# The second score product of prompt attention on the other 64 partitions of TensorE

## The chip, the cores and the metric

The kernel runs on one core of a Trainium2 chip. The metric is the device time of one execution in microseconds (us); the time before is the median of three runs.

## The reference

One inference step of a decoder trunk with two layers, for one prompt of 512 tokens and eight samples of one token that share the weights. Each layer has a token-mixer block, a cross-attention and a SwiGLU feed-forward. The mixer block holds a native sparse attention with three branches (compressed, selected and sliding-window keys). This case is about the prompt's side of that attention:

```
N_HEADS, N_KV, HD = 8, 2, 64          (4 heads share one group of keys and values)
logits_c = (q . ck) * scale + bias      compressed keys, at most 31 per query tile
logit_s  = (q . k_sel) * scale + bias   selected blocks of 64 keys
logit_w  = (q . k_win) * scale + bias   window of 512 keys
p = softmax(mask(logit)) of each branch on its own
o = g0 * (p_c . cv) + g1 * (p_s . v_sel) + g2 * (p_w . v_win)
```

With 512 tokens there are eight blocks of 64 and 16 may be selected, so for the prompt every block is selected, and the window of 512 covers all earlier keys as well. Selected and window branch therefore both are causal attention over all 512 positions, with keys of their own (`k_sel`, `k_win`).

## The kernel before, in words

Activations stand transposed: the width of the model lies on the 128 partitions and the 520 tokens (512 of the prompt, 8 samples) on the free axis. `z[:, u, :]` holds the outputs of the input projection in tiles of 128 columns. In the tiles 0 to 3 lies query head i of key group 0 on the partitions 0 to 63 and head i of group 1 on the partitions 64 to 127; tile `Z_K + 2` holds the keys of the selected branch and tile `Z_K + 4` those of the window, again group 0 on the lower and group 1 on the upper half.

A layer runs as a row of blocks. All engines meet at the end of a block before any of them starts the next. Three of them matter here, once in each of the two layers:

- The block that ends with line 934 prepares the operands; among other things VectorE scales the queries in `z` in place (L923).
- The **compression block** (lines 960 to 1009). VectorE and ScalarE copy compression inputs side by side (`side_by_side`, L958, four copies each), TensorE spreads a norm factor (L966), which VectorE copies (L996), and then multiplies all of it with the compression weights (L971). After that product VectorE and ScalarE finish the compressed keys `ck` and values `cv` (L984 to L1009).
- The **attention block** (lines 1053 to 1239), with 32 steps: for each i of the four heads of a group, for each group g, for each tile t of 128 queries. Step n works on head i + 4g, and its queries see `w = (t + 1) * 128` keys, so that w goes 128, 256, 384, 512, and again.

In the attention block each engine has its order written out by hand. TensorE starts with `score(0)` and two quarters of a gate unit, and then does for each step n: `turn(n)` transposes the probabilities of step n (L1094, L1095), `score(n + 1)` makes the logits of the next step (L1082 to L1084), `gate` does a quarter of a gate projection (L1122: eight products with 260 columns), `values(n)` multiplies the transposed probabilities with the values (L1108, L1111), and `gate` does another quarter. The gate quarters are work of a later stage that is put here to fill TensorE. VectorE does for each step: copy the window half of the transposed probabilities (L1178), `read` the logits out of PSUM with bias and maximum (L1155 to L1160), take a half gate unit (L1199), `normalise` (L1165 to L1173), and keep the output (L1183). ScalarE does the other copy (L1226), the exponentials (L1218, L1219) and the gate's tanh (L1238).

The lines that the change touches are in `score`. The query tile is the stationary operand, the keys are the moving one, and both are the 64 partitions of group g:

```
q = z[r, i, t * P:(t + 1) * P]                                   # r: the 64 partitions of group g
e.matmul(pg[:, 0, 0, 0:w], q, z[r, Z_K + 2, 0:w], ...)           # L1082, selected branch
e.matmul(pg[:, 0, 1, 0:w], q, z[r, Z_K + 4, 0:w], ...)           # L1083, window branch
e.matmul(pa[0][:, 2 * P:2 * P + nc_], q, ck[r, 0:nc_], ...)      # L1084, compressed; signals `logit`
```

The three outputs lie in three different PSUM banks. A product of 32-bit floats becomes two instruction pairs, a weight load and a matmul each: below, the passes of L1082 are called A1 and A2, those of L1083 B1 and B2, those of L1084 C1 and C2. TensorE takes them in the order A1, A2, B1, B2, C1, C2.

Of the kernel before, what the change touches and what calls it, by code (L numbers as in the profile page):

```python
# [8 lines left out]
F32 = mybir.dt.float32  # L9
# [7 lines left out]
P = 128  # L17
D_MODEL = 1024
KC = D_MODEL // P
SEQ = 512  # L20
# [8 lines left out]
N_HEADS, N_KV, HD = 8, 2, 64  # L29
HPG = N_HEADS // N_KV  # L30
# [87 lines left out]
def build(nc, A, O):  # L118
# [5 lines left out]
    def sem(name):  # L124
        s = owner[-1].enter_context(nc.semaphore(name))
        sems.append(s)
        return s
# [19 lines left out]
    def sb(scope, name, shape, dt=F32):  # L147

        seen[name] = seen.get(name, 0) + 1
        if seen[name] > 1:  # L150
            name = f"{name}_{seen[name]}"
        return scope.enter_context(nc.sbuf_tensor(name, shape, dt))

    with stack:
# [4 lines left out]
        act_lo_at = (nc.sbuf_base + 31) // 32 * 32  # L159
        act_lo = sb(stack, "act_lo", [P, KC, TOK], F32R)  # L160
        act_f = nc.alloc_sbuf_tensor_at("act_f", [P, KC, TOK], F32, offset=act_hi_at)
        room = nc.alloc_sbuf_tensor_at("room", [P, KC, TOK], F32, offset=act_lo_at)
        w_raw = sb(stack, "w_raw", [P, RING, KC * P])
        w_hi_at = (nc.sbuf_base + 31) // 32 * 32
        w_hi = sb(stack, "w_hi", [P, 2, KC * P], F32R)
# [13 lines left out]
        pg = stack.enter_context(nc.psum_tensor("pg", [P, 2, 2, 512], F32))  # L179
# [597 lines left out]
        for L in range(DEPTH):  # L777
          with phase_semaphores():
# [5 lines left out]
            z, oac, u_c, us_c, w1, w2, b2row, cbias, gateT, k_new, nat_new, q_blk = (S[n] for n in (  # L784
                "z", "oac", "u_c", "us_c", "w1", "w2", "b2row", "cbias", "gateT", "k_new", "nat_new", "q_blk"))
            Z_K, Z_A, Z_C = 4, 10, 16
# [151 lines left out]
            with phase_semaphores(), ExitStack() as outer:  # L938
              with ExitStack() as scope:
                ck = sb(outer, "ck", [P, NCH])  # L940
                cv = sb(outer, "cv", [NCH, P])
                pairs = sb(scope, "pairs", [P, 8, 4, NCH])
                first = sb(scope, "first", [P, 2, NCH + 1])
                second = sb(scope, "second", [P, 2, NCH + 1])
                thp = sb(scope, "thp", [P, 2, NCH])
                pr_used, comp, half2, pre, thd, hid = (sem(n) for n in (
                    "pr_used", "comp", "half2", "pre", "thd", "hid"))
                cmp2, ck_ready, cv_ready = (sem(n) for n in ("cmp2", "ck_ready", "cv_ready"))
                rn_bc = sem("rn_bc")
                N0 = S["norm0"]  # L950

                def side_by_side(e, kv):

                    for q in range(2):
                        for g in range(2):
                            src = z[g * HD:(g + 1) * HD, Z_K + kv, 0:SEQ].rearrange("p (n i q) -> p q i n", i=8, q=2)[:, q]
                            dst = pairs[q * HD:(q + 1) * HD, :, 2 * kv + g, :]
                            (e.copy(dst, src) if e is nc.scalar else e.tensor_copy(dst, src)).then_inc(pr_used, 1)  # L958

                with nc.Block() as block:  # L960
                    @block.tensor
                    def _(e):
                        for tt in range(5):
                            w, at_ = (P, tt * P) if tt < 4 else (NB, SEQ)
                            cut = ident[:] if tt < 4 else ident[:, P - NB:P]
                            mm = e.matmul(N0.bc[:, at_:at_ + w], N0.r[:, tt:tt + 1].broadcast_to([P, P]), cut, start=True, stop=True)  # L966
                        mm.then_inc(rn_bc, 1)
                        e.wait_ge(pr_used, 8)
                        for kv in range(2):
                            for i in range(8):  # L970
                                mm = e.matmul(pg[:, 0, 0, kv * 64:(kv + 1) * 64], w1[:, kv, i, :], pairs[:, i, 2 * kv:2 * kv + 2, :],  # L971
                                              start=i == 0, stop=i == 7)
                        mm.then_inc(comp, 1)
                        e.wait_ge(hid, 1)
                        e.matmul(pa[0][:, 0:NCH], w2[:, 0, :], pairs[:, 0, 0, :], start=True, stop=True)
                        e.matmul(pa[1][0:NCH, 0:P], pairs[:, 0, 1, :], w2[:, 1, :], start=True, stop=True).then_inc(cmp2, 1)

                    @block.scalar
                    def _(e):
                        side_by_side(e, 1)  # L980
                        e.wait_ge(comp, 1)
                        src = pg[:, 0, 0, 0:128].rearrange("p (k g n) -> p k g n", k=2, g=2)
                        for g in range(2):
                            e.copy(second[g * 64:(g + 1) * 64, :, 0:NCH], src[64:128, :, g, :]).then_inc(half2, 1)  # L984
                        e.wait_ge(pre, 1)
                        e.activation(thp[:], first[:, :, 0:NCH], ACT.Tanh, scale=0.5).then_inc(thd, 1)
                        e.wait_ge(cmp2, 1)
                        e.activation(ck[:], pa[0][:, 0:NCH], ACT.Identity, bias=vecs[:, V_B2:V_B2 + 1]).then_inc(ck_ready, 1)

                    @block.vector  # L990
                    def _(e):
                        link = lambda i: dve_chain(e, i)
                        link(e.memset(second[:], 0.0))
                        side_by_side(e, 0)
                        e.wait_ge(rn_bc, 1)
                        e.tensor_copy(S["factor"][:], N0.bc)  # L996
                        e.wait_ge(comp, 1)
                        src = pg[:, 0, 0, 0:128].rearrange("p (k g n) -> p k g n", k=2, g=2)
                        for g in range(2):
                            link(e.tensor_copy(first[g * 64:(g + 1) * 64, :, 0:NCH], src[0:64, :, g, :]))  # L1000
                        e.wait_ge(half2, 2)
                        link(e.tensor_tensor(first[:, :, 0:NCH], first[:, :, 0:NCH], second[:, :, 1:NCH + 1], ALU.add))
                        e.tensor_tensor(first[:, :, 0:NCH], first[:, :, 0:NCH],
                                        cbias[:].rearrange("p (k o) -> p k o", o=1).broadcast_to([P, 2, NCH]), ALU.add).then_inc(pre, 1)
                        e.wait_ge(thd, 1)

                        e.scalar_tensor_tensor(pairs[:, 0, 0:2, :], thp[:], 1.0, first[:, :, 0:NCH], ALU.add, ALU.mult).then_inc(hid, 1)
                        e.wait_ge(cmp2, 1)
                        e.tensor_tensor(cv[:], pa[1][0:NCH, 0:P], b2row[0:NCH, :], ALU.add).then_inc(cv_ready, 1)  # L1009

              with ExitStack() as scope:
# [22 lines left out]
                def step(n):  # L1034

                    i, k = divmod(n, STEPS)
                    g, t = divmod(k, QT)
                    return i, g, t, n % 2, slice(g * HD, (g + 1) * HD), (t + 1) * P, 7 + 8 * t
# [14 lines left out]
                with nc.Block() as block:  # L1053
# [20 lines left out]
                    def _(e):  # L1074
                        def score(n):
                            i, g, t, s, r, w, nc_ = step(n)
                            if n:
                                e.wait_ge(lg_read, n)
                                if n >= 2:
                                    e.wait_ge(o_read, n - 1)  # L1080
                            q = z[r, i, t * P:(t + 1) * P]
                            e.matmul(pg[:, 0, 0, 0:w], q, z[r, Z_K + 2, 0:w], start=True, stop=True)  # L1082
                            e.matmul(pg[:, 0, 1, 0:w], q, z[r, Z_K + 4, 0:w], start=True, stop=True)  # L1083
                            e.matmul(pa[0][:, 2 * P:2 * P + nc_], q, ck[r, 0:nc_], start=True, stop=True).then_inc(logit, 1)  # L1084

                        def turn(n):
# [42 lines left out]
                        e.wait_ge(ck_ready, 1)  # L1129
                        e.wait_ge(cv_ready, 1)  # L1130
                        score(0)
                        for j in range(EACH):
                            gate(j)
                        for n in range(NSTEP):
                            turn(n)
                            if n + 1 < NSTEP:
                                score(n + 1)
                            for at_, j in enumerate(quanta(n)):
                                if at_ == 1:
                                    values(n)  # L1140
                                gate(j)
                            if len(quanta(n)) < 2:
                                values(n)
# [1055 lines left out]
            with ExitStack() as scope:  # L2199
                v0 = L * U_END  # L2200
                c0 = L * CONV_END
                sq, t, ms, r = S["norm_c"]
# [186 lines left out]
```

## Time and profile before

| | |
|---|---|
| median of 3 runs | 3264.23 us (3264.06 to 3268.31) |
| the profiled execution's own time | 3277.67 us |
| its span in the profile | 3275.9 us |
| TensorE busy (matmul) | 2950.7 us, 90% of the span |
| VectorE, ScalarE busy | 1512.3 us (46%), 881.6 us (27%) |
| granted TensorE clock, mean | 0.894 of full speed |
| attention block, layer 0 | first score at 239.5 us, last one at 473.0 us |
| attention block, layer 1 | first score at 1840.7 us, last one at 2074.0 us |

Rows of a timeline begin with the start in us from the span's begin and the duration in us, then engine, line, operation and operands; PE are matmuls, PEld are the weight loads that stand ahead of them on the same engine, xN says that N neighbours of one kind are merged, and a bracket gives the idle time ahead of the row and what ended it ("issue": nothing that the profile shows). The end of a matmul is modelled, so starts are what is read here. In the view of groups the columns are line, engine, operation, operands, shapes, count, then busy time and mean duration of one in ns. In the view of windows they are stretch, its length, busy time (and count) of PE, PEld, VectorE, ScalarE and GpSimd, the granted TensorE clock, the share of the DMA engines, and GB/s.

### The profile page before, as it was taken

To read this page: it belongs to the slowest core of one execution; us is meant where nothing else is said; L and a number is where in the kernel's file an instruction comes from. 1 tells how busy PE (TensorE), PEld (TensorE's weight loads), DVE (VectorE), ACT (ScalarE), POOL (GpSimd) and SP (SyncE) were. 2 spreads that over 40 slices of the span, in tenths; PEclk is the share of its full clock that TensorE was granted. 3 is DMA by queue.
4 is the path that set the end of the run, shared out by engine and by line. 5 is a ranking of instruction groups with operands and counts; after the bars stand their busy time and mean duration, and the time that the engine had idled before them with its cause. 6 is when DMAs were issued, how large, how long until landed. Compare 5 with 4: busy or idle time off the path is not lost. (4 is left out here: it accounts for less than half of the span.)

```text
span 3275.9 us, 49028 instructions
## 1 busy us (share of the span) xinstructions
PE 2950.7 (90%) x18896; PEld 2624.7 (80%) x18896; DVE 1512.3 (46%) x3238; ACT 881.6 (27%) x1957; POOL 163.4 (5%) x118
## 2 busy tenths in 40 slices
PE   5989998989799698999989899799888978799997
PEld 3977777777689687999989677678667968799997
DVE  3334446766343225554242444477663341455523
ACT  2123325630022122222221332355001221322221
POOL 1000000000002002000020000000000120300001
PEclk8979998998699667999989799899887985799998
DMA  5331226533144112333332212455232340123331
GB/s 162 99 110 56 59 62 188 180 108 94 45 148 142 59 39 58 91 91 91 95 81 72 107 56 69 120 180 179 74 90 79 104 167 1 52 84 91 90 94 56
DMA packets 486396, 312.81 MB, mean 95 GB/s; under 512 B 111702, under 2 KB 464284, under 8 KB 485636
## 3 DMA queue, kind: packets, MB, share of 16 engines
q1 hardware_dynamic: 451604, 301.79, 31.0%
q10 hardware_dynamic: 34560, 7.88, 1.1%
q8 instruction: 151, 2.47, 0.3%
q14 instruction: 81, 0.66, 0.1%
HBM read 290.37 MB, written 28.07 MB: 97 GB/s over the span
## 5 line engine op out<-in xcount | busy, mean ns | idle before, releaser
L335 PE MATMUL pg<-act_hi,w_lo 128*128 128x260 f32 x2304 | 483.6, 292 | 71.8 <-DVE act_lo L426 46.3
L335 PE MATMUL pg<-act_lo,w_hi 128*128 128x260 f32 x2304 | 476.9, 290 | 0.0
L335 PE MATMUL pg<-act_hi,w_hi 128*128 128x260 f32 x2304 | 476.3, 289 | 0.0
L297 DVE TENSOR_TENSOR w_lo<-w_raw,w_hi 128x1024 fp32r<-128x1024 f32 x216 | 266.0, 1232 | 400.0 <-ACT w_hi L289 400.0
L335 PEld LDWEIGHTS pg<-act_hi,w_lo 128*128 128x128 f32 x2304 | 367.3, 195 | 80.8 <-DVE w_lo L297 36.6
L335 PEld LDWEIGHTS pg<-act_lo,w_hi 128*128 128x128 f32 x2304 | 368.4, 196 | 0.0
L335 PEld LDWEIGHTS pg<-act_hi,w_hi 128*128 128x128 f32 x2304 | 368.2, 195 | 0.0
L289 ACT CAST w_hi<-w_raw 128x1024 fp32r<-128x1024 f32 x216 | 225.9, 1046 | 418.4 <-PE pg L335 342.8
L1351 DVE COPY pair<-pg 64x256 f32<-64x256 f32 x512 | 218.5, 427 | 113.3 <-PE pg L1447 63.0
L1447 PE MATMUL pg<-pair,w 128*128 128x256 f32 x1024 | 264.6, 381 | 0.0
L1122 PE MATMUL pg<-act_f,w_raw 128*128 128x260 f32 x1024 | 262.7, 401 | 0.0
L1351 ACT COPY pair<-pg 64x256 f32<-64x256 f32 x512 | 186.8, 365 | 174.7 <-PE pg L1429 99.2
L1122 PEld LDWEIGHTS pg<-act_f,w_raw 128*128 128x128 f32 x1024 | 187.3, 193 | 36.5 <-issue 10.6
L1429 PE MATMUL pg<-ident,ring 128*128 128x128 f32 x1024 | 160.0, 281 | 36.0 <-DMA ring<-in_cache_kv 24.5
L1447 PEld LDWEIGHTS pg<-pair,w 128*128 128x128 f32 x1024 | 175.6, 192 | 13.3
L1429 PEld LDWEIGHTS pg<-ident,ring 128*128 128x128 f32 x1024 | 122.6, 144 | 79.3 <-ACT pair L1351 33.3
L1479 PE MATMUL pg<-act_f,w_raw 128*128 128x260 f32 x512 | 144.7, 446 | 3.3 <-DVE room L1805 2.6
L335 PE MATMUL pg<-hid_hi,w_lo 128*128 128x260 f32 x704 | 141.9, 283 | 0.0
L335 PE MATMUL pg<-hid_hi,w_hi 128*128 128x260 f32 x704 | 141.5, 282 | 0.0
L335 PE MATMUL pg<-hid_lo,w_hi 128*128 128x260 f32 x704 | 141.3, 282 | 0.0
L1479 PEld LDWEIGHTS pg<-act_f,w_raw 128*128 128x128 f32 x512 | 112.6, 225 | 32.3 <-issue 9.8
L372 POOL TENSOR_TENSOR sq_hi<-sq_hi 128x520 f32<-128x520 f32 x48 | 69.9, 1456 | 1116.7 <-ACT sq_hi L364 1115.1
(416 smaller groups left out, 4285.7 us busy)
## 6 DMA issues: line engine op xcount, KB each, us to landing
ring<-in_cache_kv SPq DMA_DIRECT2D x512, 128.0 KB, 2.3
w_raw<-in_w_ffn_in SPq DMA_DIRECT2D x88, 512.0 KB, 3.8
w_raw<-in_w_in SPq DMA_DIRECT2D x80, 512.0 KB, 4.0
cmem<-in_cache_mem SPq DMA_DIRECT2D x16, 1024.0 KB, 12.7
w_raw<-in_w_ffn_out SPq DMA_DIRECT2D x32, 512.0 KB, 3.6
gate_scratch<-z SPq DMA_DIRECT2D x32, 260.0 KB, 2.3
G<-gate_scratch SPq DMA_DIRECT2D x32, 260.0 KB, 5.1
win<-in_cache_win SPq DMA_DIRECT2D x16, 512.0 KB, 5.1
```

Source lines behind the costliest of these rows:

```text
L289: (e.copy(dst, src) if e is nc.scalar else e.tensor_copy(dst, src)).then_inc(whi_ready, 1)
L297: e.tensor_tensor(w_lo[:, n % 2, :], w_raw[:, v % RING, :], w_hi[:, n % 2, :].bitcast(F32), ALU.subtract).then_inc(w_ready, 1)
L335: mm = e.matmul(pg[:, ts, h, 0:wd], w[:, wk], x[:, k0 + k, at:at + wd], start=first and k == 0 and n == 0, stop=last and k == kn - 1 and n ...
L372: e.tensor_tensor(self.acc, self.acc, self.square_of(c), ALU.add).then_inc(sq_used, 2 if c == 1 else 1)
L1122: mm = e.matmul(pg[:, 1, h, 0:HALF], w_raw[:, v % RING, k * P:(k + 1) * P], act_f[:, k, h * HALF:(h + 1) * HALF], start=k == 0, stop=k == ...
L1351: mm = copy(pair[q * HD:(q + 1) * HD, j % 2, :, g, 32 * r:32 * r + 32], src[:, q])
L1429: mm = e.transpose(pg[:, 0, m % 2, x * P:(x + 1) * P], ring[:, n % 2, 4 * r + x, kv * P:(kv + 1) * P], ident[:])
L1447: mm = e.matmul(pg[:, 1, n % 2, kv * 256:(kv + 1) * 256], w1[:, kv, 2 * r + i, :], pair[:, m // 4 % 2, 2 * r + i, :, :].rearrange("p g n - ...
L1479: mm = e.matmul(pg[:, 1, h, 0:HALF], w_raw[:, v % RING, k * P:(k + 1) * P], act_f[:, k, h * HALF:(h + 1) * HALF], start=k == 0, stop=k == ...
```

## The change

A new tile `crossed` holds, for each half of the partitions, what the other half of `z` holds of the four query tiles and of the window keys. It is filled in the compression block, five copies of 64 x 512 on ScalarE (from group 1) and five on VectorE (from group 0). The product of the window branch then takes query and keys from `crossed`, that is from the 64 partitions that the product before it does not use. Its output, and all else, stays. `crossed` lies over `act_lo`, which is free in these blocks.

```diff
+        crossed = nc.alloc_sbuf_tensor_at("crossed", [P, HPG + 1, SEQ], F32, offset=act_lo_at)
...
+                def cross_over(e, g):
+
+                    for i in range(HPG + 1):
+                        src = z[g * HD:(g + 1) * HD, i if i < HPG else Z_K + 4, 0:SEQ]
+                        dst = crossed[(1 - g) * HD:(2 - g) * HD, i, :]
+                        e.copy(dst, src) if e is nc.scalar else e.tensor_copy(dst, src)
...
                     @block.scalar
                     def _(e):
                         side_by_side(e, 1)
+                        cross_over(e, 1)
                         e.wait_ge(comp, 1)
...
                         e.wait_ge(rn_bc, 1)
                         e.tensor_copy(S["factor"][:], N0.bc)
+                        cross_over(e, 0)
                         e.wait_ge(comp, 1)
...
                             e.matmul(pg[:, 0, 0, 0:w], q, z[r, Z_K + 2, 0:w], start=True, stop=True)
-                            e.matmul(pg[:, 0, 1, 0:w], q, z[r, Z_K + 4, 0:w], start=True, stop=True)
+                            x = slice((1 - g) * HD, (2 - g) * HD)
+                            e.matmul(pg[:, 0, 1, 0:w], crossed[x, i, t * P:(t + 1) * P], crossed[x, HPG, 0:w], start=True, stop=True)
                             e.matmul(pa[0][:, 2 * P:2 * P + nc_], q, ck[r, 0:nc_], start=True, stop=True).then_inc(logit, 1)
```

The order of instructions on TensorE is the same before and after. On VectorE the new copies stand in the compression block between the factor (`factor`) and the first read of the compression product (`first`); so it stood before:

```order
L958 COPY pairs<-z 64x8x32 x4
L996 COPY factor<-pn 128x520
L1000 COPY first<-pg 64x2x32 x2
L1002 TENSOR_TENSOR first<-first,second 128x2x32
L1003 TENSOR_TENSOR first<-first,cbias 128x2x32
```

and so it stands with the change, whose line numbers are some ten higher:

```order
L959 COPY pairs<-z 64x8x32 x4
L1005 COPY factor<-pn 128x520
L966 COPY crossed<-z 64x512 x5
L1010 COPY first<-pg 64x2x32 x2
L1012 TENSOR_TENSOR first<-first,second 128x2x32
L1013 TENSOR_TENSOR first<-first,cbias 128x2x32
```

Five copies came in ahead of the read that waits for the product; nothing else moved. On ScalarE five more stand likewise between its copies of `pairs` and that of `second`.

## Rows read from the trace of the kernel before

**Rows 1.** Windows: four steps of the attention block, layer 0 and layer 1.

```profile
421.31:451.52 30.21, 30.21 (x161) 23.07 (x160) 14.22 (x64) 9.49 (x36) 0.00 (x0) 1.00 0.21 62
...
2022.35:2052.57 30.21, 30.21 (x161) 23.08 (x160) 14.22 (x64) 9.50 (x36) 0.00 (x0) 1.00 0.22 63
```

**Rows 2.** Waits of PEld, 250 to 475 us: total us, times, longest us.

```profile
PEld pa L1108 <- issue: 7.8, 23, 0.3
...
PEld pa L1108 <- DVE nmx L1160: 2.4, 7, 0.3
```

**Rows 3.** Timeline, TensorE, the scores of a step with w = 512.

```profile
442.57 0.27 PE L1095 MATMUL pa<-ident,s_cm 128*23 128x128 f32 x1
...
442.77 0.29 PEld L1082 LDWEIGHTS pg<-z 64*128 64x128 f32 x2 [0.20 <-issue]
443.31 0.19 PEld L1083 LDWEIGHTS pg<-z 64*128 64x128 f32 x1 [0.24 <-issue]
443.74 0.19 PEld L1083 LDWEIGHTS pg<-z 64*128 64x128 f32 x1 [0.24 <-issue]
444.17 0.19 PEld L1084 LDWEIGHTS pa<-ck,z 64*128 64x128 f32 x1 [0.24 <-issue]
444.60 0.19 PEld L1084 LDWEIGHTS pa<-ck,z 64*128 64x128 f32 x1 [0.24 <-issue]
444.82 1.61 PEld L1122 LDWEIGHTS pg<-act_f,w_raw 128*128 128x128 f32 x8
```

**Rows 4.** Timeline, weight loads: scores with w = 256, 384 and 128.

```profile
428.55 0.29 PEld L1082 LDWEIGHTS pg<-z 64*128 64x128 f32 x2 [0.22 <-issue]
...
429.73 1.61 PEld L1122 LDWEIGHTS pg<-act_f,w_raw 128*128 128x128 f32 x8
...
435.12 0.29 PEld L1082 LDWEIGHTS pg<-z 64*128 64x128 f32 x2 [0.21 <-issue]
...
436.73 1.61 PEld L1122 LDWEIGHTS pg<-act_f,w_raw 128*128 128x128 f32 x8
...
451.52 0.29 PEld L1082 LDWEIGHTS pg<-z 64*128 64x128 f32 x2 [0.20 <-issue]
451.74 0.30 PEld L1083 LDWEIGHTS pg<-z 64*128 64x128 f32 x2
451.96 0.30 PEld L1084 LDWEIGHTS pa<-ck,z 64*128 64x128 f32 x2
452.28 1.61 PEld L1122 LDWEIGHTS pg<-act_f,w_raw 128*128 128x128 f32 x8
```

**Rows 5.** Timeline, VectorE and TensorE: what follows the scores with w = 512.

```profile
446.40 0.17 DVE L1160 TENSOR_SCALAR nmx<-mx 128x3 f32<-128x3 f32 x1
...
446.77 0.19 PEld L1108 LDWEIGHTS pa<-pT,nat 128*64 128x64 f32 x2 [0.34 <-DVE nmx L1160]
...
449.62 0.48 DVE L1173 TENSOR_SCALAR s_lg<-s_lg,coef 128x512 f32<-128x512 f32 x1
...
450.23 1.01 PEld L1094 LDWEIGHTS pn<-ident,s_lg 128*128 128x128 f32 x8
```

**Rows 6.** Timeline, compression block of layer 0: product, then readers on ScalarE and VectorE.

```profile
228.76 7.09 PE L971 MATMUL pg<-pairs,w 128*128 128x64 f32 x32 [0.31 <-ACT pairs L958]
...
228.48 0.70 DVE L996 COPY factor<-pn 128x520 f32<-128x520 f32 x1 [0.53 <-PE pn L966]
235.88 0.47 DVE L1000 COPY first<-pg 64x64 f32<-64x64 f32 x2 [6.70 <-PE pg L971]
...
235.88 0.44 ACT L984 COPY second<-pg 64x64 f32<-64x64 f32 x2 [7.17 <-PE pg L971]
```

**Rows 7.** Groups by shape, ScalarE and VectorE, compression block: copies of 64 x 256.

```profile
L958 ACT COPY pairs<-z 64x256 f32<-64x256 f32 x4 | 2.5, 621 | 8.8 <-PEq L801 8.7
...
L958 DVE COPY pairs<-z 64x256 f32<-64x256 f32 x4 | 1.5, 373 | 0.1
```

**Rows 8.** The page's DMA issues: the gate's weights, KB each, us to landing.

```profile
w_raw<-in_w_in SPq DMA_DIRECT2D x80, 512.0 KB, 4.0
```

## The prediction

> **What bounds the kernel now.** I read the windows first. Four steps of the attention block take 30.21 us wherever they stand, in layer 0 and in layer 1; TensorE is busy in all of it, at a granted clock of 1.00 (2.4 GHz), VectorE in 14.22 us and ScalarE in 9.5 [rows 1]. So this block is TensorE's. Next the waits, to see whether semaphores hide in that busy time: only the weight load of L1108 is ever put down to another engine, 7 times with 0.3 us; but the same load idles the same 0.3 us 23 times with no releaser at all [rows 2]. That gap is thus not a wait for VectorE. The timeline agrees: after the scores with 512 keys, VectorE has the maxima at 446.40 + 0.17 = 446.57 and TensorE comes for them at 446.77; the probabilities are there at 449.62 + 0.48 = 450.10 and TensorE starts the transposes at 450.23 [rows 5]. VectorE is early by 0.20 and 0.13 us. Both times count from the end of the scores, so a shorter `score` moves chain and TensorE alike, and what it saves comes off the step.
>
> Now `score` itself, from its first weight load to that of the next gate quarter. With w = 512: 442.77 to 444.82, that is 2.05 us [rows 3]. With 256, 384 and 128: 1.18, 1.61 and 0.76 us [rows 4]. Each 128 columns more add 0.43 us, for four passes (A1, A2, B1, B2): 0.108 us per pass and 128 columns, which is two 2.4 GHz cycles per column. With 512 the passes start 0.43 us apart and each weight load starts as the pass before it starts, so the loads lie hidden [rows 3]. With 128 a pair of passes takes 0.22 us [rows 4]: about 0.11 us each, and that is the load's pace as well, since six loads and the tail make up the 0.76. I take **0.11 us for a load**.
>
> The third price is that of another shape. L1095 streams its 128 columns from 442.57, 0.11 us at the pace above, and the first score load comes only at 442.77 [rows 3]: 0.09 us more, at the step from 128 rows to 64. The same extra stands at the other side: C1 starts with the load at 444.60, C2 needs a load of 0.11 and 31 columns (0.03), and the gate's load comes at 444.82, some 0.09 later. So **a change of shape costs 0.09 us** and then leaves the next load uncovered. The Trainium skill, page "TensorEngine Tiling (Array Packing)", section "Key Properties", says that changing the tiling mode drains TensorE, but that going to another tile of the same mode does not. The first half agrees with these 0.09 us; the second no row here shows, since no two neighbours in this program stand on different halves.
>
> **The change part by part.**
>
> *The copies.* Per layer five copies of 64 x 512 on each of ScalarE and VectorE. The nearest rows are the copies of `pairs` from the same `z`, 64 x 256 with a stride: 621 ns on ScalarE, 373 ns on VectorE [rows 7]. Twice that is my upper bound for twice the elements: 5 x 1.24 = 6.2 us and 5 x 0.75 = 3.7 us. Both engines then wait for the product of L971: ScalarE idles 7.17 us, VectorE 6.70 us [rows 6]. So the copies cost nothing: their cover is that product, 7.09 us of TensorE, on which they don't depend. If ScalarE's copies came out longer than 7.17 us, `second` and all behind it would be late by the rest, once per layer. Nobody waits for the copies but the block's end, 3 us later.
>
> *The move of the window product.* TensorE's order and its six loads and passes stay. What can change is that B1 and B2 stand on other rows than A2 and C1. If the array lets them stream beside each other, A2 runs with B1, and B2 with C1 and C2, and one of four passes and the third product's tail vanish. The trace of before has no such pair, so I bound it.
>
> Lower bound of the gain: none, if one product streams at a time. Upper bound: one load ahead, then A1, then A2 with B1, then B2 over the rest, then the change of shape: 0.11 + 3 passes + 0.09. With 512 that is 0.11 + 1.29 + 0.09 = 1.49 against 2.05, a gain of 0.56; with 384 (pass 0.325) 1.18 against 1.61, 0.43; with 256 (0.215) 0.85 against 1.18, 0.33; with 128 none, because six loads one after another need what the scores take today. A set of four steps gains 1.32 us; there are 16 sets (32 steps in each of two layers), so 21 us.
>
> In between lies the case I take. In every row the next load starts with the start of the pass before it [rows 3], so B1's load may only start when A2 does. B1 then runs 0.11 us behind A2. With 512: load 0.11, A1 0.43, load of B1 0.11, B1 and B2 0.86, change of shape 0.09, together 1.60, a gain of 0.45. With 384: 0.22 + 3 x 0.325 + 0.09 = 1.28, gain 0.33. With 256 the two loads of C end just behind B2: 0.22 + 0.65 + 0.02 + 0.09 = 0.98, gain 0.20. With 128 none. A set gains 0.98 us, **16 sets 16 us**. It is nearest to the rows: it changes nothing in how loads are seen to start.
>
> *What is late next.* Nothing within a step: VectorE's copy of the transposes (L1178) starts with the scores and is done before they are, even when these are a quarter shorter, and its margins of 0.20 and 0.13 us stay [rows 5]. The gate's weights come as 512 KB per two steps, 4.0 us to landing [rows 8], under about 15 us. Behind the block all engines meet, and what follows starts earlier by the whole gain.
>
> *The sum.* 3277.67 - 16 = 3262 us for the profiled execution. The median of the runs is 13 us below that execution; I subtract the same 16 us there: 3264.2 - 16 = **3248 us**.
>
> **The rivals.**
>
> 1. *Loads run ahead.* B1's load passes A2 and all of the 21 us come: 3264 - 21 = 3243 us. The loads of before can't tell, since with one set of rows a load must wait until the spare weights are in use. The Trainium skill, page "TensorE: Matmul & The Clock Gate", Part 3, "The mechanism", says that a weight load is pulled ahead of matmuls in flight when the row groups differ; by it this rival would be the forecast. The same section says that loads overlap matmuls only if row groups differ, and there the trace disagrees: A2's load lies under A1 on the same rows [rows 3].
>
> 2. *No overlap.* The passes go one after the other whatever rows they use; the copies are hidden, and the time stays at 3264 us. For it: these are 32-bit products in two passes each, and nothing in the trace shows two at a time. Against it: TensorE pays for going from 128 to 64 rows [rows 3], so it does treat the half as a shape of its own.
>
> 3. *Slower: other rows count as another shape.* Then A2 to B1 and B2 to C1 each cost 0.09 us and an uncovered load of 0.11, as between L1095 and the scores. That is 0.40 us in the 48 steps with w of 256 and more, 0.18 us in the 16 with 128, where loads lie bare already: 22 us, 3286 us. It decides as soon as the array is emptied ahead of B1. For it: every change of shape in this block costs so. Against it: rows and columns are the same in number, only their place differs.
>
> **How the numbers follow.** Some overlap: 0.70, of it 0.42 for the forecast (3248) and 0.28 for loads ahead (3243). No overlap: 0.20 (3264). Emptied array: 0.10 (3286). A measurement here can tell 0.2%, 6.5 us, from no change; both cases of overlap lie beyond it. So faster 0.70, same 0.20, slower 0.10. The range has to take in no overlap to hold 8 in 10: from 3240, a little under loads ahead, to 3268, where the slowest run of before lies. The likeliest case's own range is 3243 to 3253.
>
> **What would show it.** Right: the score's stretch from first load to gate load falls from 2.05 to about 1.6 us with 512 keys, from 1.61 to 1.28, from 1.18 to 0.98, and stays at 0.76 with 128; four steps take about 29.2 us in place of 30.21; L1083's first matmul starts about 0.11 us after A2's. Rival 1: 1.49 us, four steps 28.9. Rival 2: starts 0.43 us apart as before. Rival 3: gaps of 0.2 us ahead of L1083 and L1084. In the compression block the ten copies should end before 235.9 us. The forecast is wrong if four steps still take 30.2 us, or if the steps get shorter and the time doesn't.

## The result, and the profile after

The changed kernel takes 3238.39 us (median of 4 runs, 3236.11 to 3239.99) against 3266.27 us for the kernel before in the same comparison: a ratio of 0.9899, 95% interval 0.9883 to 0.9915. It is faster, as forecast, but by about twice as much: 28 us by these medians, 33 us by the ratio, where the prediction had 16; and the median lies 1.6 us below the range's lower end of 3240.

| | before | after |
|---|---|---|
| profiled execution's own time | 3277.67 us | 3238.64 us |
| its span | 3275.9 us | 3236.9 us |
| TensorE busy (matmul) | 2950.7 us | 2912.6 us |
| four steps of the attention block | 30.21 us | 28.06 us |
| score with 512, 384, 256, 128 keys | 2.05, 1.61, 1.18, 0.76 us | 1.19, 0.97, 0.75, 0.54 us |

The two profiled executions lie 39 us apart, more than the gain, because that of the kernel before was itself 13 us above the median of its runs.

The page's busy times after; the ten more instructions on DVE and on ACT are the copies:

```profile
## 1 busy us (share of the span) xinstructions
PE 2912.6 (90%) x18896; PEld 2600.6 (80%) x18896; DVE 1514.7 (47%) x3248; ACT 887.0 (27%) x1967; POOL 163.4 (5%) x118
```

The windows view of four steps in layer 0 after, which answers to [rows 1]: 2.15 us less, still all TensorE, at the same granted clock of 1.00.

```profile
406.75:434.81 28.06, 28.06 (x162) 21.75 (x161) 14.13 (x64) 9.49 (x36) 0.00 (x0) 1.00 0.24 67
```

The timeline of the weight loads after, scores with 512 keys, which answers to [rows 3]. L1092 is the selected product (A), L1094 the window product (B), L1095 the compressed one (C), L1133 the gate:

```profile
426.92 0.18 PEld L1092 LDWEIGHTS pg<-z 64*128 64x128 f32 x1 [0.20 <-issue]
426.93 0.18 PEld L1094 LDWEIGHTS pg<-crossed 64*128 64x128 f32 x1
427.03 0.19 PEld L1092 LDWEIGHTS pg<-z 64*128 64x128 f32 x1
427.03 0.19 PEld L1094 LDWEIGHTS pg<-crossed 64*128 64x128 f32 x1
427.46 0.19 PEld L1095 LDWEIGHTS pa<-ck,z 64*128 64x128 f32 x1 [0.24 <-issue]
427.88 0.19 PEld L1095 LDWEIGHTS pa<-ck,z 64*128 64x128 f32 x1 [0.24 <-issue]
428.11 0.30 PEld L1133 LDWEIGHTS pg<-act_f,w_raw 128*128 128x128 f32 x2
```

And the matmuls of the same score:

```profile
426.92 0.69 PE L1092 MATMUL pg<-z 64*128 64x512 f32 x1
426.93 0.69 PE L1094 MATMUL pg<-crossed 64*128 64x512 f32 x1
427.45 0.59 PE L1092 MATMUL pg<-z 64*128 64x512 f32 x1
427.46 0.59 PE L1094 MATMUL pg<-crossed 64*128 64x512 f32 x1
427.88 0.30 PE L1095 MATMUL pa<-ck,z 64*128 64x31 f32 x2
```

This is neither the forecast nor any of its rivals. B1 does not wait for A2: it starts 0.01 us after A1, with a load of its own that starts 0.01 us after A1's. Then A2 and B2 start 0.01 us apart. The two products run side by side in both of their passes, so two of the four passes are hidden, 0.86 us with 512 keys: 2.05 becomes 428.11 - 426.92 = 1.19. C stands on A's rows and comes when A2 has streamed; its tail is not hidden.

With 128 keys, where the prediction saw no gain because of six loads in a row (compare [rows 4]):

```profile
434.81 0.18 PEld L1092 LDWEIGHTS pg<-z 64*128 64x128 f32 x1 [0.20 <-issue]
434.81 0.18 PEld L1094 LDWEIGHTS pg<-crossed 64*128 64x128 f32 x1
434.92 0.19 PEld L1092 LDWEIGHTS pg<-z 64*128 64x128 f32 x1
434.92 0.19 PEld L1094 LDWEIGHTS pg<-crossed 64*128 64x128 f32 x1
435.02 0.30 PEld L1095 LDWEIGHTS pa<-ck,z 64*128 64x128 f32 x2
435.35 1.61 PEld L1133 LDWEIGHTS pg<-act_f,w_raw 128*128 128x128 f32 x8
```

Four loads take the time of two: loads for different rows run at the same time as well. The score takes 0.54 us, 0.22 less than before. The four steps' scores lose 0.22 + 0.43 + 0.64 + 0.86 = 2.15 us, which is what the four steps lose, and 16 such sets make 34 us.

In the compression block the copies lie where the prediction put them. Timelines of ScalarE, VectorE and TensorE after, which answer to [rows 6]:

```profile
226.98 2.69 ACT L966 COPY crossed<-z 64x512 f32<-64x512 f32 x5
234.14 0.45 ACT L993 COPY second<-pg 64x64 f32<-64x64 f32 x2 [4.47 <-PE pg L979]
...
227.47 1.76 DVE L966 COPY crossed<-z 64x512 f32<-64x512 f32 x5
234.14 0.47 DVE L1010 COPY first<-pg 64x64 f32<-64x64 f32 x2 [4.90 <-PE pg L979]
...
227.01 7.09 PE L979 MATMUL pg<-pairs,w 128*128 128x64 f32 x32 [0.29 <-ACT pairs L959]
```

They take 2.69 and 1.76 us, the product still 7.09, and both engines still wait for it, 4.47 and 4.90 us in place of 7.17 and 6.70.

### The profile page after: what moved, and what is told of

It reads as the page before. It is cut to its first block and busy times, and to the rows that moved or that the text cites. A ratio compares the mean times of both kernels' runs of the same rounds, so it can differ in the third digit from the quotient of the medians.

```text
span 3236.9 us, 49048 instructions
## 1 busy us (share of the span) xinstructions
PE 2912.6 (90%) x18896; PEld 2600.6 (80%) x18896; DVE 1514.7 (47%) x3248; ACT 887.0 (27%) x1967; POOL 163.4 (5%) x118
## 5 line engine op out<-in xcount | busy, mean ns | idle before, releaser
L1133 PE MATMUL pg<-act_f,w_raw 128*128 128x260 f32 x1024 | 263.3, 401 | 0.0
L1133 PEld LDWEIGHTS pg<-act_f,w_raw 128*128 128x128 f32 x1024 | 187.8, 193 | 36.6 <-issue 10.6
L1458 PEld LDWEIGHTS pg<-pair,w 128*128 128x128 f32 x1024 | 175.4, 191 | 13.3
```

Of the source, the lines that this page charges most:

```text
L1133: mm = e.matmul(pg[:, 1, h, 0:HALF], w_raw[:, v % RING, k * P:(k + 1) * P], act_f[:, k, h * HALF:(h + 1) * HALF], start=k == 0, stop=k == ...
L1458: mm = e.matmul(pg[:, 1, n % 2, kv * 256:(kv + 1) * 256], w1[:, kv, 2 * r + i, :], pair[:, m // 4 % 2, 2 * r + i, :, :].rearrange("p g n - ...
```

## The experiments

My theory after this result: two products on different halves of the rows run side by side whole, the copies are free, and nothing is given back elsewhere. Each ratio below is against the kernel before in the same comparison.

**The changed kernel again, with more rounds.** Its edit is none.

> The changed kernel once more, with more rounds. Theory (two products on different halves of the rows stream side by side, both passes of the one beside both of the other): four steps take 28.06 us in place of 30.21 as in the profile after, 2.15 us less, times 16 sets 34 us, so the whole kernel should be 34 us faster (ratio 0.9895). Rival (part of it is given back outside the attention block, since the medians differ by 28 us only): 28 us or less (0.9915 or more), and some other stretch of the trace that is longer in every run.

3237.63 against 3271.18 us, ratio 0.9890 (0.9869 to 0.9912). The medians are 33.5 us apart, and the 34 us of the block are within the interval. The 28 us of the first medians were the scatter of few runs; no stretch that takes something back has to be looked for.

**The copies alone.**

```diff
-  e.matmul(pg[:, 0, 1, 0:w], crossed[x, i, t * P:(t + 1) * P], crossed[x, HPG, 0:w], start=True, stop=True)
+  e.matmul(pg[:, 0, 1, 0:w], q, z[r, Z_K + 4, 0:w], start=True, stop=True)
```

> The ten copies per layer stay, the window product takes query and keys from z on the rows of its own group as before. Theory: scores as before (2.05, 1.61, 1.18, 0.76 us), copies hidden under the compression product, so the time before within 3 us (ratio 0.999 to 1.001). Rival (the copies themselves cost something that the gain hides): up to 2.7 us per layer on the longer engine, 5 us slower.

Ratio 1.0007 (0.9995 to 1.0020): no difference. The scores are as before, 2.05 us with 512 keys and 0.76 with 128. The copies cost nothing that this measurement can see, which bears out the cover.

**Another tile on the same rows.**

```diff
-                        dst = crossed[(1 - g) * HD:(2 - g) * HD, i, :]
+                        dst = crossed[g * HD:(g + 1) * HD, i, :]
...
-                            x = slice((1 - g) * HD, (2 - g) * HD)
+                            x = r
```

> The copies go to the same half that they come from, so the window product reads another tile but stands on the same 64 rows as the product ahead of it. Theory (the rows do it): scores as before, 2.05 us with 512 keys, the time before within 3 us. Rival (the place of the operands does it, two products no longer reading the same stationary tile and its neighbours in z): scores near 1.19 us with 512 keys and the time of the changed kernel, some 28 to 34 us faster.

Ratio 1.0007 (0.9993 to 1.0020). Its weight loads, scores with 512 keys:

```profile
351.99 0.29 PEld L1092 LDWEIGHTS pg<-z 64*128 64x128 f32 x2 [0.20 <-issue]
352.53 0.19 PEld L1094 LDWEIGHTS pg<-crossed 64*128 64x128 f32 x1 [0.24 <-issue]
352.96 0.19 PEld L1094 LDWEIGHTS pg<-crossed 64*128 64x128 f32 x1 [0.24 <-issue]
...
354.04 0.52 PEld L1133 LDWEIGHTS pg<-act_f,w_raw 128*128 128x128 f32 x3
```

The passes are 0.43 us apart again, 2.05 us in all, with the same copies and the same tile names as in the changed kernel. Only the half of the rows differs, so the half is what makes the gain.

**The compressed product between the two.** Here B is written behind C, which must wait for A.

```diff
                             e.matmul(pg[:, 0, 0, 0:w], q, z[r, Z_K + 2, 0:w], start=True, stop=True)
                             x = slice((1 - g) * HD, (2 - g) * HD)
-                            e.matmul(pg[:, 0, 1, 0:w], crossed[x, i, t * P:(t + 1) * P], crossed[x, HPG, 0:w], start=True, stop=True)
-                            e.matmul(pa[0][:, 2 * P:2 * P + nc_], q, ck[r, 0:nc_], start=True, stop=True).then_inc(logit, 1)
+                            e.matmul(pa[0][:, 2 * P:2 * P + nc_], q, ck[r, 0:nc_], start=True, stop=True)
+                            e.matmul(pg[:, 0, 1, 0:w], crossed[x, i, t * P:(t + 1) * P], crossed[x, HPG, 0:w], start=True, stop=True).then_inc(logit, 1)
```

> The changed kernel with the compressed product ahead of the window product: A (rows g), C (rows g), B (other rows); logit is signalled by B. Theory 1 (products start in the order of the program, and one starts as soon as its rows are free): C waits for A on the same rows, B starts a few ns after C and runs beside it alone; score with 512 keys 0.11 + 0.86 + 0.86 + 0.09 = 1.92 us, with 128 about 0.64, so 0.13 us per step less than before, 8 us in all. Theory 2 (TensorE takes whichever product has free rows): B runs beside A as in the changed kernel, 1.19 us with 512 keys, 34 us faster.

Ratio 0.9902 (0.9885 to 0.9920). Theory 1 fell. The matmuls of a score with 512 keys; C is L1094 here and B is L1095:

```profile
346.68 0.69 PE L1092 MATMUL pg<-z 64*128 64x512 f32 x1
346.69 0.69 PE L1095 MATMUL pg<-crossed 64*128 64x512 f32 x1
347.21 0.59 PE L1092 MATMUL pg<-z 64*128 64x512 f32 x1
347.22 0.59 PE L1095 MATMUL pg<-crossed 64*128 64x512 f32 x1
347.64 0.30 PE L1094 MATMUL pa<-ck,z 64*128 64x31 f32 x2
```

B starts 0.01 us after A1 and nearly 1 us ahead of C, which stands in front of it in the program. TensorE does not start its products in the order in which they are written: B passes A2, C1 and C2, whose rows are busy. The score takes 1.19 us, as in the changed kernel.

**How far ahead: six C between A and B.** The edit is on the kernel with the order A, C, B.

```diff
-                            e.matmul(pa[0][:, 2 * P:2 * P + nc_], q, ck[r, 0:nc_], start=True, stop=True)
+                            for _ in range(6):
+                                e.matmul(pa[0][:, 2 * P:2 * P + nc_], q, ck[r, 0:nc_], start=True, stop=True)
```

> Order A, six times C (the same product written six times), B on the other rows. It asks how far ahead TensorE takes a product whose rows are free. Theory 1 (it looks past many queued passes): B's first load starts some 13 ns after A's first pass as with one C, and the score with 512 keys is about 1.05 + 6 x 0.14 = 1.9 us with B hidden. Theory 2 (it looks only a few passes ahead): B starts when A or some of the C are done, with 512 keys the score is 2 to 2.7 us.

A single execution took 3330.31 us; what counts here is its trace. The matmuls of a score with 512 keys; C is L1095, B is L1096, the gate L1134:

```profile
365.96 1.12 PE L1092 MATMUL pg<-z 64*128 64x512 f32 x2
366.92 1.08 PE L1095 MATMUL pa<-ck,z 64*128 64x31 f32 x9
367.74 0.69 PE L1096 MATMUL pg<-crossed 64*128 64x512 f32 x1
367.84 0.49 PE L1095 MATMUL pa<-ck,z 64*128 64x31 f32 x3
368.27 0.59 PE L1096 MATMUL pg<-crossed 64*128 64x512 f32 x1
368.79 0.49 PE L1134 MATMUL pg<-act_f,w_raw 128*128 128x260 f32 x1
```

A starts at 365.96 and B only at 367.74, when nine of the twelve C passes have started and three are left. The score takes 2.83 us, a little more than theory 2 allowed. The count of nine is the same in all 64 steps, with 128 keys as with 512. With one C three passes stood ahead of B as well (A2, C1, C2), and it went at once. That suggested a reach of three passes, and the next run was made to test it.

**Two C between A and B.** The same edit with `range(2)`.

> Order A, twice C, B on the other rows: five passes (A2 and four of C) stand between A1 and B1. Theory (B starts as soon as no more than three passes of the other rows are still to start ahead of it, as with six C, where its load came 4 ns after the ninth of twelve C passes, and with one C, where three stood ahead and it came 13 ns after A1): B's first load comes right after the first C pass starts, 0.96 us after the score's begin with 512 keys and 0.33 us with 128; the score takes about 2.0 us with 512 keys. Rival (the reach is not counted in passes but in time, B comes some 0.35 us ahead of the last C): B later with 512 keys, near 1.0 to 1.1 us and not tied to a C pass. Rival 2 (two products fit, six don't, the reach is longer than three): B's load 13 ns after A1, score 1.3 us.

A single execution took 3278.57 us, one of the kernel before 3274.6, which is too few to rank them. The matmuls of a score with 512 keys, with lines as in the run before:

```profile
353.19 1.12 PE L1092 MATMUL pg<-z 64*128 64x512 f32 x2
354.15 0.19 PE L1095 MATMUL pa<-ck,z 64*128 64x31 f32 x1
354.16 0.69 PE L1096 MATMUL pg<-crossed 64*128 64x512 f32 x1
354.18 0.50 PE L1095 MATMUL pa<-ck,z 64*128 64x31 f32 x3
354.69 0.59 PE L1096 MATMUL pg<-crossed 64*128 64x512 f32 x1
355.21 0.49 PE L1134 MATMUL pg<-act_f,w_raw 128*128 128x260 f32 x1
```

B comes 0.97 us after A, right behind the first C pass: C2, C3 and C4 are left, three passes. The score takes 2.02 us. With 128 keys B comes after 0.33 us, again right behind the first C pass, as in all 64 steps, and the score takes 0.76 us as before. The rivals, a reach in time or a longer one, fell. With one product more between the two, A and B no longer run side by side at all, and the score takes as long as before; a part of that is the second C itself, which the kernel before does not have.

**The copies without their cover.**

```diff
                         side_by_side(e, 1)
-                        cross_over(e, 1)
                         e.wait_ge(comp, 1)
+                        cross_over(e, 1)
...
-                        cross_over(e, 0)
                         e.wait_ge(comp, 1)
+                        cross_over(e, 0)
```

> The changed kernel with the copies behind the wait for the compression product, so that their cover is gone. Theory (copies are free only because they lie under that product): ScalarE's five take 2.7 us as in the profile after, ahead of its copy of second, on which the rest of the block waits; the block from the first copy of pairs to the first score grows from 13.3 to 16.0 us, 2.7 us per layer, 5.4 us in all, so some 28 us faster than before in place of 33.5. Rival (the block has slack elsewhere): the time of the changed kernel.

Ratio 0.9918 (0.9900 to 0.9936), medians 29.8 us apart. ScalarE's timeline in the compression block of layer 0:

```profile
228.87 2.55 ACT L959 COPY pairs<-z 64x256 f32<-64x256 f32 x4 [8.95 <-PEq L802]
238.60 2.69 ACT L966 COPY crossed<-z 64x512 f32<-64x512 f32 x5 [7.18 <-PE pg L979]
241.19 0.44 ACT L993 COPY second<-pg 64x64 f32<-64x64 f32 x2
```

And TensorE's first matmul of the attention block:

```profile
244.81 0.55 PE L1092 MATMUL pg<-z 64*128 64x128 f32 x1 [0.78 <-PEq L968]
```

It comes at 244.81, 15.9 us after the first copy, where it was 13.3 us in the changed kernel: 2.6 us per layer, as expected. That is the price of the copies without the product over them. The total agrees with it, but its interval alone would not tell 5 us.

**One change of shape less.** The prediction put a price of 0.09 us and a bare load on each change of shape. There are more of them in a step, and one can go: the product of compressed values, with 7 to 31 rows, stands between products with 128 rows.

```diff
-                cv = sb(outer, "cv", [NCH, P])
+                cv = sb(outer, "cv", [P, P])
...
+                        link(e.memset(cv[:], 0.0))
...
-                pTc = sb(scope, "pTc", [NCH, 2, P])
+                pTc = sb(scope, "pTc", [P, QT, P])
...
-                            e.matmul(out, cv[0:nc_, r], pTc[0:nc_, s, :], start=False, stop=True).then_inc(pv, 1)
+                            e.matmul(out, cv[:, r], pTc[:, t, :], start=False, stop=True).then_inc(pv, 1)
...
+                    @block.gpsimd
+                    def _(e):
+                        e.memset(pTc[:], 0.0).then_inc(ptc_zero, 1)
...
-                            e.copy(pTc[0:nc_, s, :], pa[1][0:nc_, 0:P]).then_inc(ptc_used, 1)
+                            if n == 0:
+                                e.wait_ge(ptc_zero, 1)
+                            e.copy(pTc[0:nc_, t, :], pa[1][0:nc_, 0:P]).then_inc(ptc_used, 1)
```

> The changed kernel, and the compressed values product (L1122) padded to 128 rows: its moving operand has one slot per query tile, zero behind the 7 to 31 rows in use, so it has the shape of the value products ahead of it. Theory (a change of shape costs 0.09 us and leaves the next load bare): one of five changes of shape per step goes, the stretch from the last value load to the gate load falls from 0.56 to about 0.42 us, 0.14 us in 64 steps, 9 us less than the changed kernel, about 42 us faster than before; with 512 keys less, as VectorE is only 0.13 us early there. Rival (rows 31 to 128 are no change of shape, the gap is the wait for the copy ptc_used): the time of the changed kernel.

3231.32 against 3274.99 us, ratio 0.9875 (0.9855 to 0.9894). Four steps take 7.75 + 6.88 + 6.00 + 6.88 = 27.5 us, each 0.14 us less than in the changed kernel, the ones with 512 keys too. First the weight loads behind the values in the changed kernel (the load of L1122 is idle 0.17 us ahead, like the gate's behind it):

```profile
431.52 0.19 PEld L1122 LDWEIGHTS pa<-pTc,cv 23*64 23x64 f32 x2 [0.17 <-issue]
431.87 0.30 PEld L1133 LDWEIGHTS pg<-act_f,w_raw 128*128 128x128 f32 x2 [0.17 <-issue]
```

and then in this one, where the load of the compressed values (L1124) follows without a gap:

```profile
263.05 1.28 PEld L1121 LDWEIGHTS pa<-pT,nat 128*64 128x64 f32 x12 [0.34 <-DVE nmx L1173]
264.31 0.25 PEld L1124 LDWEIGHTS pa<-pTc,cv 128*64 128x64 f32 x2
264.72 0.30 PEld L1135 LDWEIGHTS pg<-act_f,w_raw 128*128 128x128 f32 x2 [0.17 <-issue]
```

The gap was the shape and no wait for `ptc_used`, which is still there. Against the changed kernel the gain of 9 us is read from the block, 0.14 us in 64 steps. The totals alone do not show it: the ratios 0.9875 and 0.9890 are 5 us apart, and their intervals overlap over most of their width. The ratio is the lowest of the kernels here.

The gate's load is still idle 0.17 us behind the padded product. That product has the gate's 128 rows, but its weights have 64 columns and the gate's have 128 (128*64 and 128*128 in the rows above). Whether that change of columns is what it idles for is open: no run here tests it alone, and the transposes, which go from 128 columns to 7 to 31 (L1105 to L1106 in the changed kernel), leave no gap.

## Why the prediction was right and where it was wrong

- *TensorE bounds the block, and what `score` saves comes off the step*: right. The four steps lost the 2.15 us that their scores lost.
- *The copies are free, because the compression product covers them*: right, and shown from both sides: alone they cost nothing, behind the product 2.6 us a layer. The bounds of 1.24 and 0.75 us a copy were high; they were taken from copies with a stride (whether the stride is what made those slow is not shown), and ScalarE took 0.54 us (2.69 / 5) and VectorE 0.35 us for one of `crossed`.
- *The halves overlap*: right, and rivals 2 and 3 fell. No gap stands ahead of L1094 with its other rows.
- *"B1's load may only start when A2 does"*: this is the step that failed. It was read from [rows 3], where each load starts with the pass ahead of it. There all products use the same rows, and the rule that the rows show holds for loads on the same rows only. B1 starts 0.01 us after A1.
- *The upper bound, "A2 with B1, then B2 over the rest"*, failed in the same way, and with it the range. Both took for granted that passes start in the order in which they are written, A1, A2, B1, B2, so that one of four passes at most can be hidden. TensorE let B1 pass A2, and two of four went. A bound built on an unseen order is no bound: I should have put both products side by side in full as its end, 0.11 + 0.86 + tail, which would have given 34 us and 3230 us.
- *With 128 keys no gain, "because six loads one after another need what the scores take today"*: failed; loads for the two halves run at once, and 0.22 us went. That is 3.5 us of the 34 (16 steps).
- *Rival 1, loads run ahead*, was nearer with 21 us, but still one pass short. The Trainium skill, page "TensorE: Matmul & The Clock Gate", Part 3, "The mechanism", draws tiles on different rows that start about 4 ns apart, and the trace agrees: A1 and B1 are 0.01 us apart. The same section of the Trainium skill says that matmuls start strictly in the order of the program and that only loads are pulled ahead; the run with the order A, C, B shows otherwise, for B's matmul starts there ahead of A2 and of C.
- *Nothing is late next*: right. After padding the steps with 512 keys, where VectorE's margins were 0.20 and 0.13 us [rows 5], shrank like the others.

The forecast of 16 us was 18 us short: 3.5 us from the steps with 128 keys, the rest from the second hidden pass in the other 48 steps and from B1's load, 0.11 us, which the forecast left bare, less C's tail, which the forecast had hidden and which stays.

## What to carry to other kernels

Two products with 64 rows of contraction each can run side by side on TensorE when one uses the upper and the other the lower 64 partitions. Here their outputs lay in different PSUM banks; whether they must was not tried. If operands have to be copied to the other half for that, look for a stretch where the copying engines wait for TensorE anyway. Write the two next to each other: here one product (two passes) between them still did no harm, and with two such products between them the score took as long as before. And count the changes of shape between neighbours: padding 7 to 31 rows to 128 with zeros was cheaper than the change.

## What the runs showed that was not expected

- TensorE starts a product ahead of others that are written before it, if its rows are free and those of the others are not. In all three runs that ask for it, it did so with three passes left ahead of it: at once with three between (order A, C, B), after two of five, and after ten of thirteen. The last two hold in all 64 steps of their traces, though B's wait changes with the keys: with six C it is 1.78 us with 512 keys and mostly 1.14 us with 128. What sets this reach is not shown.
- Weight loads for different halves of the rows run at the same time: four loads in the 0.22 us of two.
- A change of the number of rows between neighbours costs in both directions: from 64 to 128 rows the gate's load comes some 0.09 us late behind C [rows 3], and from 128 to 7 to 31 rows it was 0.14 us per step that came back with the padding.
- Starts leave the order of the program; the signal at the end did not. In the order A, C, B it is B that signals `logit`, and VectorE, which waits for that, first reads the logits 0.77 us after B's second pass starts (347.22). With two C, where B also ends last, it is 0.63 us (from 354.69):

```profile
347.99 0.69 DVE L1166 CUSTOM_DVE_ANT_0 s_lg<-pg,toep_h 128x512 f32<-128x512 f32 x1 [0.65 <-PE pg L1095]
...
355.32 0.69 DVE L1167 CUSTOM_DVE_ANT_0 s_lg<-pg,toep_h 128x512 f32<-128x512 f32 x1 [1.46 <-PE pg L1096]
```

B has the same columns in both, so in the first its signal came 0.14 us later than B alone asks for. What stands out there is C, written ahead of B, which starts only at 347.64, when B is all but through. The signal looks as if it had waited for C; that it always does is not shown.
